# Queries of own blocks 1 to 3 moved from the projection into attention of block 0, from bf16 copies of x and weights kept in DRAM

## The diff under test

In the projection only block 0 still makes its queries (`with_q`). x of blocks 1 to 3 and the scaled query weights, both already bf16 in SBUF, are stored to DRAM, and loaded back at the end of the recurrence with fresh rotary tables. The queries of tiles 4 to 15 then go through the slot list, one tile every 3.6 pairs from pair 9: two halves of the matmul (`qp`), the norm (`qs`), the rotation (`qn`) and the transposes (`qt`). The norm's constant column of each own tile is kept in `colQ`. The first load of the residual waits for the last query tile, and the second comes later, after five pieces of weights.

```diff
+for t_ in range(4, 16):
+    p_ = 9 + round(3.6 * (t_ - 4))
+    for u_, o_ in ((("qp", t_, 0), 0), (("qp", t_, 1), 1), (("qs", t_), 2), (("qn", t_), 4), (("qt", t_), 7)):
+        SLOTS[p_ + o_].append(u_)
...
+    def with_q(blk):
+        return blk == 0
# SyncE, in the projection
+                if blk == 1:
+                    e.wait_ge(s_winq, 8)
+                    e.dma_start(out=wqb_d[:, :].rearrange("p (c n) -> p c n", c=8),
+                                in_=winq.v(0, [[768, 8], [1, 512]])).then_inc(d_wqs, 16)
+                if blk < 4:
+                    e.wait_ge(d_xT[blk % 3], 16)
+                    e.dma_start(out=xb_d[(blk - 1) * 128:blk * 128, :], in_=xT[blk % 3].full()).then_inc(d_xs[blk - 1], 16)
# SyncE, ahead of attention
+            e.wait_ge(s_scan, 24)
+            e.wait_ge(s_yl, 8)
...
+            e.dma_start(out=wq.full(), in_=wqb_d[:, :]).then_inc(d_wq, 16)
+            for b in range(3):
+                e.dma_start(out=xq[b].full(), in_=xb_d[b * 128:(b + 1) * 128, :]).then_inc(d_xq[b], 16)
...
             e.wait_ge(s_yln, 16)
-            e.wait_ge(s_scan, 24)
+            e.wait_ge(s_fp, USE["qt", 15] + 1)
             x_load(0)
-            x_load(1)
...
# TensorE: projection
-                    if own(blk):
+                    if with_q(blk):
                         mm(PS(b0, 0, [[1, 512]]), x_.c(c * 512 + i * 128, c * 512 + (i + 1) * 128),
                            winq.c(c * 768, c * 768 + 512), c == 0, c == 7)
# TensorE: slots
+            def qp(t, part):
+                if part == 0:
+                    bank_free(USE[u])
+                    e.wait_ge(d_wq, 16)
+                    e.wait_ge(d_xq[blk - 1], 16)
+                for c in range(4 * part, 4 * part + 4):
+                    i_ = mu(u, xq[blk - 1], c * 512 + i * 128, wq.c(c * 512, (c + 1) * 512), c == 0, c == 7)
+            def qt(t):
+                bank_free(USE[u])
+                e.wait_ge(s_qrq, t - 3)
+                for g in range(4):
+                    i_ = e.transpose(out=PSB(BANK[USE[u]], g * 128, [[1, 128]]), in_=qrf[t % 3].c(g * 128, (g + 1) * 128), ...)
# ScalarE: slots
+            def qs(t):
+                e.wait_ge(s_ssf, t - 3)
+                q.on(act(ssf[k].c(8, 16), ssf[k].c(0, 8), AF.Ln, scale=1.0 / 64, bias=colQ.c(t, t + 1)))
+                e.wait_ge(q.sem, q.n)
+                act(ssf[k].c(16, 24), ssf[k].c(8, 16), AF.Exp, scale=-0.5).then_inc(s_srq, 1)
# GpSimd: slots: qp part 1 squares qf into sqf; qn multiplies by the sine table and adds
# VectorE: slots
+            def qp(t, part):   # part 1
+                    e.tensor_copy(out=qf[t % 2].full(), in_=FB(("qp", t, 0))).then_inc(s_fd, 1)
+            def qs(t):         # once a block also two products that scale the tables
+                e.tensor_reduce(out=ssf[k].c(0, 8), in_=sqf[k].v(0, [[32, 8], [256, 2], [1, 32]]), axis=AX.XY, op=ALU.add)
+            def qn(t):
+                tt(qnf[k]..., qf[k]..., ssf[k].v(16, [[0, 2], [1, 8], [0, 32]]), ALU.mult)
+                tt(sqf[k]..., qnf[k]..., tqC[blk - 1]..., ALU.mult).then_inc(s_cpq, 1)
+            def qt(t):
+                e.tensor_copy(out=QT[blk].v(i * 128, [[512, 4], [1, 128]]), in_=PSB(...)).then_inc(s_fd, 1)
```

More of the change, by code:

```diff
@@ L118, in squares_until @@
     return sum(1 if added(t_, k) else 8 for t_ in range(tb + 1))
-EMPTIES = {"lssq": "a", "assq": "a", "out": "d", "hssq": "a", "up": "a", "down": "d", "pgate": "d", "proj": "d"}
+EMPTIES = {"lssq": "a", "assq": "a", "out": "d", "hssq": "a", "up": "a", "down": "d", "pgate": "d", "proj": "d", "qp": "d", "qt": "d"}
 PAIRS = NIT // 2
@@ L148 @@
     if u_[0] in EMPTIES:
-        if u_[0] == "down" and u_[3]:
-            USE[u_] = USE[u_[:3] + (0,)]
+        if u_[0] in ("down", "qp") and u_[-1]:
+            USE[u_] = USE[u_[:-1] + (0,)]
             continue
@@ L201, in build_program @@
     out_d = nc.dram_tensor("out", [D, TOK], F32, kind="ExternalOutput").ap()
+    wqb_d = nc.dram_tensor("wqb", [128, 4096], BF16).ap()
+    xb_d = nc.dram_tensor("xb", [3 * 128, 4096], BF16).ap()
     wbf_d = nc.dram_tensor("wbf", [20 * 128, 4096], BF16).ap()
@@ L217, in build_program @@
     thb = K.take("thb", 20, BF16)
+    colQ = K.take("colQ", 16, F32)
     KT = [K.take(f"KT{i}", 512, BF16) for i in range(8)]
@@ L288, in build_program @@
     rlt = [T(nc, f"rlt{i}", 512, F32, set_at + 8192 + i * 2048) for i in range(2)]
+    Q = Place(nc, set_at + 12288, END)
+    wq = Q.take("wq", 8 * 512, BF16)
+    xq = [Q.take(f"xq{i}", 8 * 512, BF16) for i in range(3)]
+    tqC = [Q.take(f"tqC{i}", 256, F32) for i in range(3)]
+    tqS = [Q.take(f"tqS{i}", 256, F32) for i in range(3)]
+    qf = [Q.take(f"qf{i}", 512, F32) for i in range(2)]
+    sqf = [Q.take(f"sqf{i}", 512, F32) for i in range(2)]
+    qnf = [Q.take(f"qnf{i}", 512, F32) for i in range(2)]
+    t2f = [Q.take(f"t2f{i}", 512, F32) for i in range(2)]
+    qrf = [Q.take(f"qrf{i}", 512, BF16) for i in range(3)]
+    ssf = [Q.take(f"ssf{i}", 32, F32) for i in range(2)]
     AT = T(nc, "AT", 32 * 512, BF16, r0)
@@ L357, in build_program @@
     s_dgl = sem("s_dgl")
+    d_wqs, d_wq = sem("d_wqs"), sem("d_wq")
+    d_xs, d_xq, d_tq = [sem(f"d_xs{i}") for i in range(3)], [sem(f"d_xq{i}") for i in range(3)], [sem(f"d_tq{i}") for i in range(3)]
+    s_tq, s_sqq, s_ssf, s_srq, s_qnq, s_cpq, s_qrq = (sem("s_tq"), sem("s_sqq"), sem("s_ssf"), sem("s_srq"), sem("s_qnq"),
+                                                      sem("s_cpq"), sem("s_qrq"))
     s_rp, s_ra, s_rd, s_yg = sem("s_rp"), sem("s_ra"), sem("s_rd"), sem("s_yg")
@@ L369, in own, with col_e @@
         return blk < 4
+    def with_q(blk):
+        return blk == 0
+    def col_e(blk, i):
+        return colQ.c(4 * blk + i, 4 * blk + i + 1) if own(blk) else colE[blk % 2].c(i, i + 1)
     def fm_before(blk):
@@ L417, in stores @@
                     e.dma_start(out=out_v[:, d, tb * 512:(tb + 1) * 512], in_=H[tb % 2].c(d * 512, (d + 1) * 512)).then_inc(d_out, 16)
+            e.wait_ge(s_scan, 24)
+            e.wait_ge(s_yl, 8)
+            e.wait_ge(d_wqs, 16)
+            for b in range(3):
+                e.wait_ge(d_xs[b], 16)
+            e.dma_start(out=wq.full(), in_=wqb_d[:, :]).then_inc(d_wq, 16)
+            for b in range(3):
+                lo = (b + 1) * 512
+                e.dma_start(out=xq[b].full(), in_=xb_d[b * 128:(b + 1) * 128, :]).then_inc(d_xq[b], 16)
+                e.dma_start(out=tqC[b].v(0, [[64, 4], [1, 64]]),
+                            in_=ropeC[lo:lo + 512, :].rearrange("(t p) f -> p t f", p=128)).then_inc(d_tq[b], 16)
+                e.dma_start(out=tqS[b].v(0, [[64, 4], [1, 64]]),
+                            in_=ropeS[lo:lo + 512, :].rearrange("(t p) f -> p t f", p=128)).then_inc(d_tq[b], 16)
             e.wait_ge(s_yln, 16)
-            e.wait_ge(s_scan, 24)
+            e.wait_ge(s_fp, USE["qt", 15] + 1)
             x_load(0)
-            x_load(1)
             for n, w in enumerate(PIECES):
@@ L434, in _ @@
                     stores(tb - 1)
+                if i == 4 and tb == 0:
+                    x_load(1)
                 if i == 11 and 1 <= tb < 3:
@@ L484, in rotate @@
                 blk, i, k = t // 4, t % 4, t % 2
-                o, sl = own(blk), blk % 2
+                o, sl = with_q(blk), blk % 2
                 sq_, qn, t2, qr = sqb[k], qnb[k], t2b[k], qrb[t % 3]
@@ L527, in _ @@
                     e.wait_ge(s_qkv, 4 * blk)
+                    if 2 <= blk < 5:
+                        e.wait_ge(d_xs[blk - 2], 16)
                     x_load(blk + 2)
@@ L559, in lssq @@
                 i_.then_inc(s_ylq, 1)
+            def qp(t, part):
+                if part:
+                    e.wait_ge(s_fd, EMPTIED[USE["qp", t, 0]][1])
+                    square(sqf[t % 2].full(), qf[t % 2].full()).then_inc(s_sqq, 1)
+            def qn(t):
+                blk, i, k = t // 4, t % 4, t % 2
+                e.wait_ge(s_tq, blk)
+                e.wait_ge(s_qnq, t - 3)
+                q.on(e.tensor_tensor(out=t2f[k].v(0, [[256, 2], [32, 8], [1, 32]]), in0=qnf[k].v(256, [[-256, 2], [32, 8], [1, 32]]),
+                                     in1=tqS[blk - 1].v(i * 64, [[32, 2], [0, 8], [1, 32]]), op=ALU.mult))
+                if t >= 7:
+                    e.wait_ge(s_fp, USE["qt", t - 3] + 1)
+                e.wait_ge(s_cpq, t - 3)
+                e.wait_ge(q.sem, q.n)
+                e.tensor_tensor(out=qrf[t % 3].v(0, [[32, 2], [64, 8], [1, 32]]), in0=sqf[k].v(0, [[256, 2], [32, 8], [1, 32]]),
+                                in1=t2f[k].v(0, [[256, 2], [32, 8], [1, 32]]), op=ALU.add).then_inc(s_qrq, 1)
             def y_sq(u):
@@ L623, in hssq @@
                         e.tensor_tensor(out=fgh[d].full(), in0=fgh[d].full(), in1=rr[1].full(), op=ALU.mult).then_inc(s_op, 1)
-            todo = {"lssq": lssq, "out": out, "up": up, "down": down, "proj": proj, "hssq": hssq}
```

(84 more changed lines are left out.)

## What the kernel has to compute

```python
hn = rms_norm(h, mix_norm[l])
z = hn @ w_in[l]                       # 1024 -> 512 q + 128 k + 128 v + 512 xr + 512 xg
q = rms_norm(q.reshape(b, s, 8, 64), q_norm[l])
k = rms_norm(k.reshape(b, s, 2, 64), k_norm[l])
q, k = axial_rope(q, ...), axial_rope(k, ...)
y_attn = block_attention(q, k, v)      # all 4096 keys
...                                    # conv, RG-LRU: y_lru
y = concat([rms_norm(y_attn, ...), rms_norm(y_lru, ...)])
h = h + y @ w_out[l]
h = h + square(relu(rms_norm(h, ...) @ w_up[l])) @ w_down[l]
h = h + sigmoid(rms_norm(h, ...) @ w_ple_gate[l]) * (p[l] @ w_ple_proj[l])
return rms_norm(h, final_norm)
```

## Where the time went without the edit

| what | value |
|---|---|
| time, median of 3 runs (lowest to highest) | 1450.58 us (1447.37 to 1464.52) |
| time of the profiled execution | 1463.17 us |
| span of its slowest core (all: 1441.0 to 1461.6) | 1461.6 us |
| TensorE busy | 1259.3 us, 86% |
| VectorE busy | 681.6 us, 47% |
| ScalarE busy | 970.4 us, 66% |
| GpSimd busy | 330.8 us, 23% |
| chain that ended last | PE 70%, ACT 12%, DVE 8%, issue 6% |

### Profiler output for the unedited kernel

One profiled execution on the slowest core, in us unless ns is written; L12 is line 12 of the kernel. 1 busy time (PEld: TensorE's weight loads), 2 busy tenths in 40 slices (PEclk: granted clock), 3 DMA queues, 4 the chain that ended last, 5 costly groups with the idle time before them and its releaser, 6 DMA issues.

```text
span 1461.6 us, 35951 instructions; the slowest of 8 cores (1441.0 to 1461.6 us)
## 1 busy us (share of the span) xinstructions
PE 1259.3 (86%) x13784; PEld 528.4 (36%) x13784; DVE 681.6 (47%) x930; ACT 970.4 (66%) x1246; POOL 330.8 (23%) x333
## 2 busy tenths in 40 slices
PE   3899997776446677999999799999899999899995
PEld 1355553322112222444443244443334344344442
DVE  1566754698892323244135542322734422464226
ACT  4444456878999898877667687666778877343214
POOL 1444523122102200400123420012540001140014
PEclk9788889878779999999999899999999999999998
DMA  8622449999920041223232152523115242246431
GB/s 206 115 37 37 57 61 114 103 116 115 110 35 2 1 139 65 95 100 106 88 117 70 49 153 98 166 89 117 59 47 163 92 146 89 90 146 204 145 144 58
DMA packets 45236, 144.04 MB, mean 99 GB/s; under 512 B 13456, under 2 KB 22800, under 8 KB 34192
## 3 DMA queue, kind: packets, MB, share of 16 engines
q1 hardware_dynamic: 32480, 110.29, 22.8%
q0 software_dynamic: 12592, 31.46, 18.2%
HBM read 164.81 MB, written 29.36 MB: 133 GB/s over the span
## 4 chain that ended last, share of the span: by engine, by line
PE 70%; ACT 12%; DVE 8%; issue 6%; POOL 2%; DMA 1%; DVEq 0%; ACTq 0%; POOLq 0%
PE ps L640 69%; ACT PT L963 6%; ACT lr L963 2%; DVE H L1266 1%; ACT L970 1%; DMA xT<-xT 1%; DVE dn L1493 1%; ACT la L963 1%; DVE y L1260 1%; DVE HF L1445 1%; POOL ylq L454 1%; DVE gz L1266 1%; POOL sqn L454 0%; POOL sumb L582 0%; DVE gz L1260 0%
## 5 line engine op out<-in xcount | busy, mean ns | idle before, releaser
L963 ACT ACTIVATE PT<-ps,misc 128x1024 bf16<-128x1024 f32 x512 | 536.3, 1122 | 94.8 <-PE ps L640 94.6
L640 PE MATMUL ps<-AT,ring 128*32 128x512 bf16 (+1 forms) x3136 | 234.3, 379 | 0.0
L640 PE MATMUL ps<-QT,KT 64*128 64x512 bf16 x1024 | 172.8, 390 | 67.7 <-ACT PT L963 62.1
L640 PE MATMUL ps<-hb,ring 128*32 128x512 bf16 (+1 forms) x3648 | 225.2, 379 | 2.6 <-ACT hb L963 1.1
L640 PE MATMUL ps<-PT,VX 128*32 128x512 bf16 x3072 | 217.8, 390 | 0.0
L1260 DVE TENSOR_TENSOR AT<-rl 128x512 bf16<-128x512 f32 x128 | 89.8, 703 | 193.8 <-ACT rl L963 193.6
L1260 DVE TENSOR_TENSOR gz<-ps,rr 128x512 f32<-128x512 f32 x64 | 44.2, 691 | 241.6 <-PE ps L640 239.0
L640 PEld LDWEIGHTS ps<-AT,ring 128*32 128x32 bf16 (+1 forms) x3136 | 107.4, 97 | 114.9 <-issue 3.0
L640 PEld LDWEIGHTS ps<-hb,ring 128*32 128x32 bf16 (+1 forms) x3648 | 102.4, 97 | 109.2 <-issue 8.3
L963 ACT ACTIVATE rl<-ps 128x512 f32<-128x512 f32 x128 | 76.4, 597 | 85.8 <-PE ps L640 80.4
L454 POOL TENSOR_TENSOR ysq<-y 128x512 bf16<-128x512 f32 x16 | 19.2, 1200 | 430.5 <-DVE y L1260 430.5
(11 more groups left out here) (133 smaller groups left out, 1499.9 us busy)
## 6 DMA issues: line engine op xcount, KB each, us to landing
ring<-wbf SPq DMA_DIRECT2D x80, 1024.0 KB, 6.0
wbf<-wst POOLq DMA_DIRECT2D x20, 1024.0 KB, 102.9
H<-xT SPq DMA_DIRECT2D x4, 2048.0 KB, 14.2
xT<-xT POOLq DMA_DIRECT2D x7, 1024.0 KB, 11.5
out<-H SPq DMA_DIRECT2D x24, 256.0 KB, 9.8
wsq<-w_in SPq DMA_DIRECT2D x8, 384.0 KB, 8.2
wsf<-w_in SPq DMA_DIRECT2D x8, 256.0 KB, 9.2
wsg<-w_in SPq DMA_DIRECT2D x8, 256.0 KB, 8.9
```

What stands on the lines that cost most here:

```text
L640: return e.matmul(out, lhsT=lhsT, rhs=rhs, start=start, stop=stop)
L963: return e.activation(out=out, in_=in_, func=func, **kw)
```

## Expected

TensorE was taken to bound projection blocks 1 to 3, and ScalarE's exponentials attention of the first block. The terms -28 + 8 + 12 = -8 us gave 1442 us, range 1425 to 1459.

## Timing with the edit

Run time went up by 2.8%.

The changed kernel took 1497.86 us (median) against 1457.55 us before in the same comparison: 1.0278 times, 95% interval [1.0193, 1.0363]. It is slower: the whole interval lies above 1, though it leaves open whether by more than 2%. The profiled execution took 1486.55 us and its slowest core, core 7, has a span of 1484.8 us.

What follows compares the result with a forecast made beforehand.

Steps and rivals of the forecast that it cites:

- Work taken out of the projection: Projection, own blocks 1 to 3: TensorE is the limit, so removing query matmuls and transposes takes off about 28 us.
- ScalarE's own addition: Attention of the first block: logarithm and exponential of the query norm, twelve times, add 6 us, about 8 with waits.
- VectorE's load: Attention of the first block: VectorE gets about 4.4 us a tile, 53 us in all, making 114 of 159.
- The stalls: Attention of the first block: late reductions hold exponentials, late-emptied banks hold TensorE; 12 us with the first reload wait.
- The case that the prediction named for the other side: Attention of the first block: VectorE lags after bursts, twelve tiles each stall ScalarE over 2 us; ends near 1460 us.
- The first wait for the reloaded x and weights: Wait for x and weights loaded back for the moved queries; counted with the stalls in 12 us.
- the sum that was forecast: Whole kernel: -28 us in the projection, +8 on ScalarE, +12 of stalls and first wait, making -8 us.

## Review

### Why the prediction was wrong

The prediction was 1442 us, 8 us faster; the kernel took 1497.86 us against 1457.55, 2.78% slower. The main cause is the fixed order in which each engine takes its units in attention of the first block. Between the first exponential and the first root of the attention normalisation, ScalarE, which sets the pace there, is idle for 66.7 us instead of 10.1, and this stretch takes 223.6 us instead of 158.4. With the same work in another order (the logarithm of a query tile two pairs later, its rotation and transposes three, GpSimd's squares for the recurrent branch ahead of the query work, VectorE's products for that branch three pairs later) the stretch took 175.7 us, and the kernel 1440.77 us, 0.9933 times the kernel before.

**Work taken out of the projection: right in kind, too large in size.** The claim was 28 us off the projection of blocks 1 to 3, from TensorE being the limit at a granted clock of 0.81. TensorE was the limit, and attention starts 23.2 us earlier (core 3 of before, one of those at full clock there, against core 7 of the changed kernel). The 0.81 was that of the profiled core and one other; the remaining six ran this stage at 0.98 to 1.00, where a block went from 28.1 us (93.18 to 121.32 in the chain of waits of core 3) to 20.5 us (93.50 to 113.96 with the change), which is 23 us in three blocks. The price was read from a core that did not stand for the others.

**ScalarE's own addition: right.** Claimed were 8 us for the logarithms and exponentials of the query norm with the waits between them; they took 6.1 us and 1.1 between them. ScalarE's busy time grew by 8.7 us in all; a second table load (1.3 us) is in that.

**VectorE's load: too high.** Claimed were 53 us of new work on VectorE, measured 41.6 (103.75 against 62.12). The cosine product took 692 ns, not the 1785 ns that it took in the projection. VectorE's share is not what failed: it is idle for more than half of the stretch.

**The stalls: the step that failed.** ScalarE's stalls and the first wait for the reloaded data together were put at 12 us, which no row gave; ScalarE's idle time grew by 56.5 us. Its waits grew by 19.3 us ahead of the query logarithms, 18.8 ahead of the logarithms for the recurrent branch's normalisation (22.8 against 4.0) and 16.7 ahead of the exponentials (19.7 against 3.0). The case that the prediction named for the other side, VectorE late by over 2 us at each of twelve tiles, is the first of these (nine stops, 4.4 us at most); the second, in which GpSimd holds TensorE, it did not have, and of the third 13.2 us were left with all orders changed. The runs show two things about order that were not weighed:

- *A step is only as early as the last one ahead of it on its engine.* GpSimd's squares for the recurrent branch depend on no query. Before, no query work stood ahead of them there, and TensorE's waits for them came to 3.1 us; with the change they stand behind the rotation of a tile, TensorE waits 16.7 us for them, ScalarE for TensorE (22.8 us of its idle time, 4.0 before) and VectorE for ScalarE. With only these squares moved ahead ScalarE's wait fell to 2.8 us and the kernel from 1.0278 to 1.013 times the one before.
- *An engine that also empties PSUM is tied to TensorE's progress.* In one stop, traced in the kernel with the branch's two orders changed and the steps of a query tile further apart, VectorE stood idle for 7.38 us until TensorE's transposes were there, before it could begin the units behind them, a reduction among them; ScalarE asked for that reduction one turn later. Such waits came to 19.3 us with the change. Longer distances between a tile's steps, which moved reduction and logarithm together, did not shorten them (29.7 us). With the logarithm two pairs later, the reduction left where it was and rotation and transposes three pairs later, ScalarE no longer waited for reductions and the kernel took 1.0086 times the one before.

The Trainium skill, on the page "TensorE: Matmul & The Clock Gate", section "Architectural detail: the array is 16× 32×32, not 1× 128×128", calls the queues of ScalarE and VectorE strict FIFOs, and GpSimd's strict for each of its own cores. The trace agrees: GpSimd's squares begin at 462.05 us, when the rotation ahead of them ends, though they need nothing of it.

**The first wait for the reloaded x and weights** was counted among the 12 us. ScalarE shows no such stop: its idle time before the exponential at 396.68 us, where the first query matmuls run, is 0.63 us, and 0.25 and 0.84 us at the two stops before it.

The sum as it came: 23.2 us won in the projection, 8.7 more of ScalarE's work, 56.5 of stalls, 1.8 later, that is 43.8 us lost between these two cores. With all three orders changed the growth in ScalarE's idle time comes to 10.9 us and the kernel to 9.6 us less than before (1440.77 against 1450.32 us). That is about the sum that was forecast, but for another order of units than the one it was forecast for.

The runs leave open how much of the last 17.3 us another order would still remove. They also don't part the stalls fully from TensorE's clock: over the stretch it was 0.82 with the change and 0.94 with the orders changed, and the same matmuls kept TensorE busy for 156.17 and 135.60 us.

### What to carry to other kernels

Free time of an engine says little when work is put into a shared list: ask for each new unit which old units will now stand behind it on the same engine, and which engine had been working ahead and will no longer. A consumer that sets the pace can ask for a result some turns after its producer (two pairs more were enough here) and not one step behind it. And where cores of one execution run at different clocks, take the price of a stage from a core that stands for most of them.

### What the runs showed of the hardware

TensorE's clock fell with the stalls, so a stall could cost TensorE more than its wait. The granted clock over the stretch was 0.92 before, 0.82 with the change and 0.94 with all three orders changed. TensorE's timeline and busy time by stretch around one stop of the changed kernel:

```profile
422.75 0.83 PE L721 MATMUL ps<-PT,VX 128*32 128x512 bf16 x12
428.49 0.61 PE L721 MATMUL ps<-QT,KT 64*128 64x512 bf16 x2 [4.91 <-ACT PT L1069]
429.49 0.61 PE L721 MATMUL ps<-QT,KT 64*128 64x512 bf16 x2 [0.39 <-ACT PT L1069]
430.03 1.47 PE L721 MATMUL ps<-PT,VX 128*32 128x512 bf16 x12
431.29 1.92 PE L721 MATMUL ps<-ylq,ones 128*32 128x512 bf16 x16
433.14 0.61 PE L887 MATMUL ps<-identb,qrf 128*128 128x128 bf16 x4
434.28 1.07 PE L721 MATMUL ps<-wq,xq 128*32 128x512 bf16 x16 [0.53 <-ACT rlt L1069]
```

```profile
416.00:423.00 7.00, 6.12 (x88) 2.33 (x84) 6.61 (x10) 5.76 (x6) 3.57 (x3) 1.00 0.01 2
...
430.00:434.00 4.00, 3.75 (x34) 1.25 (x32) 0.00 (x0) 1.97 (x3) 1.00 (x1) 0.50 0.00 0
434.00:440.00 6.00, 5.10 (x66) 1.74 (x66) 4.96 (x8) 4.76 (x5) 1.35 (x1) 0.97 0.00 0
```

After a wait of 4.91 us TensorE ran at 0.50, the lower of its two levels (1.2 GHz): twelve matmuls took 1.47 us instead of 0.83, and sixteen 1.92 us instead of the 1.07 us that a like group took at 434.28 us. In the second of these fences the clock is the third number from the end.

The order of units reaches VectorE's durations too. The cosine product of 512 columns, 1785 ns in the projection, was 692 ns in the stretch, with the same access pattern in the code of both. What differs is whether GpSimd's sine product of the same tile begins before it or behind it, in the projection of before (core 0) and in the changed kernel:

```profile
77.68 1.26 POOL L494 TENSOR_TENSOR t<-qn,GSq 128x512 f32<-128x512 f32 x1 [14.57 <-DVE qn L1260]
77.70 1.79 DVE L1260 TENSOR_TENSOR sq<-qn,GCq 128x512 f32<-128x512 f32 x1 [0.17 <-DVE qn L1260]
...
458.87 0.69 DVE L1379 TENSOR_TENSOR sqf<-qnf,tqC 128x512 f32<-128x512 f32 x1
458.91 1.77 POOL L632 TENSOR_TENSOR t2f<-qnf,tqS 128x512 f32<-128x512 f32 x1 [6.58 <-DVE qnf L1379]
```

Where GpSimd begins first, its product takes 1.26 us and VectorE's 1.79; where VectorE begins first, VectorE's takes 0.69 us and GpSimd's 1.77. With GpSimd's squares earlier, one cosine product fell within these squares (466.26 to 471.19 us on GpSimd) and took 1.34 us.
